# Norm weights, norm biases and a look-ahead mask of a decoder layer: loaded as rows and replicated over partitions by four matmuls

### What was edited?

- `c_ahead` is stored once (32 x 256) and loaded into 32 partitions that are free at the time; the RMS weights are loaded as one row. With `c_groups` (128 x 128, which adds up and spreads over the four groups of 32 partitions; it was a late load) they form `row_loads` on ScalarE's queue.
- After the transposes of the rotary key TensorE spreads both: `groups_m` rows 0 to 31 against the mask into `att0`, a row of ones against the RMS row into `att1`. ScalarE copies them to the old tiles.
- `ln_ffn_g` and `ln_ffn_b` are loaded by one DMA as 4 x 2 x 512. With a 4 x 128 matrix (`c_spread`, over the start of the tile `t_hid`) TensorE writes the spread weights and biases into `acc0` and `acc1` after the last of the `pq` work, and VectorE reads them there in the last LayerNorm.
- The eight broadcast loads of `late_loads` are gone: it has 5 loads where it had 12; ScalarE's queue has 5 where it had 4 behind `bias_loads`.

```diff
@@ BANK_USES
-    "att0": ["bias", "kc", "nsa0", "nsa1", "nsa2", "ct", "nsa3"]
+    "att0": ["bias", "ahead", "kc", "nsa0", "nsa1", "nsa2", "ct", "nsa3"]
-    "att1": ["kpet", "vc", "nsa0", "nsa1", "nsa2", "ct", "nsa3"]
+    "att1": ["kpet", "rms", "vc", "nsa0", "nsa1", "nsa2", "ct", "nsa3"]
@@ constants
+        "c_spread": np.repeat(np.eye(GRP, dtype=np.float32), TOK, 1),
-        "c_ahead": np.tile(ahead, (GRP, 1)),
+        "c_ahead": ahead,
@@ tiles
+        spread_m = hid[0:GRP, :, :, :].rearrange("p a h t -> p (a h t)")
-            [("ffn_g", [P, 512], F32), ("ffn_b", [P, 512], F32)])
+            [("ffn_rows", [GRP, 2, 512], F32)])
+        rms_row, ahead_own = c_nat[0:1, 0, :], c_t[0:TOK, 0, :]
@@ loads
-            (own_m[:, :], a["c_own"]), (rope_q[:, :, :], a["c_rope_q"]), (ahead[:, :], a["c_ahead"]),
-            (rms_g[:, :], a["kv_norm"].partition_broadcast(P))]
-        late_loads = [(keys_t[:, :, :], a["keys_t"]), (ln_t[:, :, :], a["ln_t"]), (groups_m[:, :], a["c_groups"]),
-                      (iota[:, :], a["c_iota"])]
-        for dst, name in ((ffn_g, "ln_ffn_g"), (ffn_b, "ln_ffn_b")):
-            for q in range(GRP):
-                late_loads.append((dst[TOK * q:TOK * (q + 1), :], a[name][512 * q:512 * (q + 1)].partition_broadcast(TOK)))
+            (own_m[:, :], a["c_own"]), (rope_q[:, :, :], a["c_rope_q"])]
+        row_loads = [(groups_m[:, :], a["c_groups"]), (ahead_own, a["c_ahead"]), (rms_row, a["kv_norm"])]
+        late_loads = [(keys_t[:, :, :], a["keys_t"]), (ln_t[:, :, :], a["ln_t"]), (iota[:, :], a["c_iota"]),
+                      (ffn_rows[:, :, :], a["ln_ffn"]), (spread_m, a["c_spread"])]
@@ TensorE, after the transposes of the rotary key
+            pe.wait_ge(cleared, 2)
+            pe.wait_ge(row_in, 16 * len(row_loads))
+            wait_empty("att0", "ahead")
+            pe.matmul(att[0][:, 0:T], groups_m[0:TOK, :], ahead_own, start=True, stop=True).then_inc(full["att0"], 1)
+            wait_empty("att1", "rms")
+            pe.matmul(att[1][:, :], ones[0:1, :], rms_row, start=True, stop=True).then_inc(full["att1"], 1)
@@ TensorE, before the sums over peer_v
+            last_two = sorted(("pq2", "pq3"), key=lambda name: lit(name) % 2)
+            for which, name in enumerate(last_two):
+                pe.wait_ge(acc_taken[which], lit(name) // 2 + 1)
+                mm = pe.matmul(acc[which][:, :], spread_m, ffn_rows[:, which, :], start=True, stop=True)
+            mm.then_inc(spread_ready, 1)
@@ ScalarE
+            for dst, src in row_loads:
+                act.dma_start(dst, src).then_inc(row_in, 16)
             take("att1", "kpet", flatten(kpe_t[:, :, :]))
+            take("att0", "ahead", ahead[:, :], T)
+            take("att1", "rms", rms_g[:, :])
@@ VectorE
+            wait_taken(dve, "att0", "ahead")
+            wait_taken(dve, "att1", "rms")
+            dve.wait_ge(spread_ready, 1)
-            chain.link(dve.tensor_tensor(res3[:, :], res3[:, :], ffn_g[:, :], ALU.mult))
+            chain.link(dve.tensor_tensor(res3[:, :], res3[:, :], acc[0][:, :], ALU.mult))
-            dve.scalar_tensor_tensor(res3[:, :], res3[:, :], inv3, ffn_b[:, :], op0=ALU.mult, op1=ALU.add).then_inc(normed, 1)
+            dve.scalar_tensor_tensor(res3[:, :], res3[:, :], inv3, acc[1][:, :], op0=ALU.mult, op1=ALU.add).then_inc(normed, 1)
```

More of the change, by code:

```diff
@@ L264, in layer_kernel @@
         kpe_raw = sb("kpe_raw", [P, TT, ROPE])
-        (kpe_rep, rope_tmp), (ffn_g, ffn_b) = overlay(
+        (kpe_rep, rope_tmp), (ffn_rows,) = overlay(
             "rope", 1024, [("kpe_rep", [P, 2, TT, GRP, HALF], F32), ("rope_tmp", [P, 4, P], F32)],
-            [("ffn_g", [P, 512], F32), ("ffn_b", [P, 512], F32)])
+            [("ffn_rows", [GRP, 2, 512], F32)])
         bias_row = sb("bias_row", [HEADS, ROW])
@@ L334, in layer_kernel @@
         bias_const, const_in, mid_in, late_in = sem("bias_const"), sem("const_in"), sem("mid_in"), sem("late_in")
+        row_in, spread_ready = sem("row_in"), sem("spread_ready")
         bias_out, bias_in = sem("bias_out"), sem("bias_in")
@@ L1344, in shared_arrays @@
         "stream": weight_stream(i), "x_all": rows_down(i["x"][0]), "mem_t": rows_down(i["mem"][0]),
-        "rel_bias": i["rel_bias"], "kv_norm": i["mla_kv_norm"][0], "w2": w2, "pe_t": pe, "ln_t": ln,
+        "rel_bias": i["rel_bias"], "kv_norm": i["mla_kv_norm"][0].reshape(1, KV_RANK), "w2": w2, "pe_t": pe, "ln_t": ln,
         "keys_t": i["peer_sub_keys"][0].transpose(2, 0, 1), "peer_u": i["peer_u"][0], "peer_v": i["peer_v"][0],
-        "ln_ffn_g": i["ln_ffn_g"][0], "ln_ffn_b": i["ln_ffn_b"][0],
+        "ln_ffn": np.stack([i[f"ln_ffn_{w}"][0].reshape(GRP, 512) for w in "gb"], 1),
     }
```

### What does the profiler show before the change?

How to read it: one execution, slowest core, us unless ns; L and a number is a source line. 1 busy time by engine, 2 the same in 40 slices (tenths; PEclk the granted TensorE clock), 3 DMA queues, 4 the chain that set the end, 5 groups by cost and what they waited for, 6 DMA issues and landing times.

```text
span 811.0 us, 7402 instructions; the slowest of 8 cores (807.2 to 811.0 us)
## 1 busy us (share of the span) xinstructions
PE 536.6 (66%) x3152; PEld 236.1 (29%) x3152; DVE 200.9 (25%) x471; ACT 55.9 (7%) x136; POOL 102.3 (13%) x87
## 2 busy tenths in 40 slices
PE   1999999789787764769778556585854042506135
PEld 1867753333332321247322001132422010000000
DVE  0101000320320110100000100144556955170531
ACT  0001000200311100100000000011112000000000
POOL 1000000011000000000000000000051578283000
PEclk9999999999887878789959665697765575555555
DMA  8999999999999999999999999999999999999992
GB/s 275 332 329 339 341 337 349 333 338 334 343 345 341 335 338 335 344 339 334 344 343 344 339 338 339 343 339 334 333 345 339 337 333 340 344 339 341 331 333 106
DMA packets 38478, 268.51 MB, mean 331 GB/s; under 512 B 5037, under 2 KB 5486, under 8 KB 6318
## 3 DMA queue, kind: packets, MB, share of 16 engines
q1 hardware_dynamic: 27936, 199.16, 72.5%
q0 software_dynamic: 9840, 68.42, 24.9%
q10 hardware_dynamic: 670, 0.47, 0.2%
HBM read 267.75 MB, written 0.28 MB: 331 GB/s over the span
## 4 chain that ended last, share of the span: by engine, by line
DMA 57%; PE 32%; DVE 5%; ACT 2%; SPq 1%; issue 1%; POOL 1%; POOLq 0%; DVEq 0%; ACTq 0%
DMA t_ring<-stream 33%; DMA t_ring<-peer_v,t_experts 16%; PE big L533 10%; PE big L546 10%; PE acc L498 5%; DMA t_ring_own<-stream 4%; DMA t_ring_x<-stream 4%; PE big L671 2%; DVE t_ring L1242 1%; SPq L440 1%; PE big L823 1%; PE acc L520 1%; PE fold L487 1%; DVE t_ring_x L1242 1%; POOL t_ring L1291 0%
## 5 line engine op out<-in xcount | busy, mean ns | idle before, releaser
L823 PE MATMUL big<-t_ring,t_diag 128*32 128x512 f32 x160 | 34.6, 967 | 114.5 <-DVE t_diag L1250 101.6
L1291 POOL DMA_INDIRECT t_ring<-peer_u,t_experts x20 | 31.4, 1571 | 428.3 <-PE acc L498 402.1
L498 PE MATMUL acc<-t_ring,t_x_own 128*32 128x512 f32 x432 | 63.4, 677 | 21.2 <-DMA t_ring<-stream 21.2
L976 DVE STREAM_TRANSPOSE t_partial<-acc 128x512 f32<-128x512 f32 (+1 forms) x37 | 25.9, 699 | 199.2 <-PE acc L498 180.3
L1242 DVE CUSTOM_DVE_ANT_0 t_ring<-t_ring,t_x_rep 128x2048 f32<-128x2048 f32 x20 | 45.7, 2290 | 63.3 <-DMA t_ring<-peer_u,t_experts 63.2
L533 PE MATMUL big<-t_x_all,t_ring 128*128 128x256 f32 x224 | 52.6, 395 | 0.1
L533 PEld LDWEIGHTS big<-t_x_all,t_ring 128*128 128x128 f32 x224 | 43.7, 198 | 9.4 <-issue 3.2
L823 PEld LDWEIGHTS big<-t_ring,t_diag 128*32 128x32 f32 x160 | 4.3, 134 | 142.4 <-DVE t_diag L1250 78.0
L546 PE MATMUL big<-t_ring,t_x_all 128*128 128x512 f32 x96 | 42.8, 599 | 0.0
L1291 POOL DMA_INDIRECT t_ring<-peer_v,t_experts x20 | 26.0, 1300 | 35.2 <-PE big L823 21.0
L498 PE MATMUL acc<-t_ring,t_y_sum 128*32 128x512 f32 x88 | 19.0, 951 | 13.2 <-DMA t_ring<-stream 12.3
(11 more groups left out here) (288 smaller groups left out, 593.6 us busy)
## 6 DMA issues: line engine op xcount, KB each, us to landing
t_ring<-stream SPq DMA_DIRECT2D x139, 1024.0 KB, 33.2
t_ring_x<-stream SPq DMA_DIRECT2D x18, 1024.0 KB, 33.3
t_ring_mem<-stream SPq DMA_DIRECT2D x14, 1024.0 KB, 33.0
t_ring_mid<-stream SPq DMA_DIRECT2D x4, 1024.0 KB, 29.4
t_ring_flat<-stream SPq DMA_DIRECT2D x4, 1024.0 KB, 33.5
t_ring_own<-stream SPq DMA_DIRECT2D x4, 1024.0 KB, 34.6
t_x_all<-x_all SPq DMA_DIRECT2D x1, 2048.0 KB, 10.4
t_mem_t<-mem_t SPq DMA_DIRECT2D x1, 2048.0 KB, 31.4
```

What stands on the lines that cost most here:

```text
L498: mm = pe.matmul(acc[lit(name) % 2][j * TOK:(j + 1) * TOK, :], tokens[:, GRP * m + j, :], w[:, j * 512:(j + 1) * 512], start=m == 0, stop= ...
L823: mm = pe.matmul(big[1][q * TOK:(q + 1) * TOK, :], diag[:, pair % 2, j, :], rows[:, q * 512:(q + 1) * 512], start=pair + j == 0, stop=pair ...
L976: dve.transpose(partial[:, n % 2, 0:cols], acc[n % 2][:, 0:cols]).then_inc(acc_taken[n % 2], 1)
L1291: pool.indirect_dma_start(place(unit), None, a["peer_" + table], bass.IndirectOffsetOnAxis(ap=experts[:, pair, j:j + 1], axis=0)).then_inc ...
```

### What were the times without the change?

| | |
|---|---|
| time, median of 3 runs | 814.97 us (814.14 to 815.79) |
| the profiled execution's own time | 812.92 us |
| its span, slowest core (core 2) | 811.0 us (cores: 807.2 to 811.0) |
| TensorE busy (matmul) | 536.6 us, 66% |
| VectorE / ScalarE / GpSimd busy | 200.9 / 55.9 / 102.3 us |
| moved by DMA | 268.51 MB, mean 331 GB/s |

### What was predicted before the run?

The DMA engines were taken to bound the kernel; 1.28 + 2.0 - 0.2 = 3.1 us less DMA time, all else 0, gave 814.97 - 3.1 = 811.9 us. Range 809.7 to 815.2 us; 67% for faster by over 0.2%.

### Faster or slower?

The kernel now needs 0.63% less time.

The changed kernel takes 811.26 us (median of 9 runs, 809.87 to 814.64) against 814.97 us (median of 9 runs of the kernel before, 814.14 to 822.62): 3.7 us less, where 3.1 less was forecast (811.9). The ratio is 0.9937, with a 95% interval of 0.9911 to 0.9962. The profiled execution took 809.87 us, 3.05 less than the one before, and its span 807.5, 3.5 less.

What follows compares the result with a forecast made beforehand.

Steps and rivals of the forecast that it cites:

- What bounds the kernel: From 2 to 794 us the 16 DMA engines bound the kernel, at about 340 GB/s.
- The bytes: Loads removed 0.917 MB, added 0.053 MB: net 0.864 MB less, 0.32% of 268.5 MB.
- Their price: Small loads priced by queue shares: 1.28 + 2.0 - 0.2 = 3.1 us less DMA time; low 2.5, high 5.1.
- The first two matmuls: After the rotary key's transposes, the heavy unit starts 1.5 us later; cost 0 on the path.
- cover: Eight units in flight, 25.7 us of landing time becoming about 24, hide TensorE's wait after the transposes.
- The upper bound of 3.3 us: Most the RMS row's matmul could delay the heavy unit: 2.7 us for 768 columns, with the wait 3.3.
- ScalarE, the queues, the last two matmuls, the tail: Two copies, load issue, 3.5 us of matmuls in 27.9 us idle, last LayerNorm reading PSUM: 0 each.
- The size: Whole change: 3.1 us less, median 811.9 us, 0.38% less than 814.97.
- The end that doesn't move with the mean: Rival, 23%: at the end the last DMA engine gains half the mean's gain, 1.5 us off, 813.5 us.
- The end that stretches: Rival, 8%, slower: the last engine falls further behind the mean; the 5.4 us idleness doubled gives 817.3 us.
- TensorE's stall: Rival, 2%: the wait after the transposes reaches the transfers; up to 3.3 us come back, 815.2 us.

Runs made afterwards that it cites:

- a set: Kernel before with the eight broadcast norm-row loads issued 16 times more, one set after another: 843.84 us, 30.0 more, 1.9 us a set.
- four runs: Changed kernel with 9 or 39 more RMS-row matmuls, 19 full matmuls, or the mask's matmul 39 times: 812.97, 863.54, 823.79, 838.76 us.
- the two later comparisons: The unaltered changed kernel measured again against the kernel before: 809.88 against 813.83 us (ratio 0.9929), then 821.81 against 825.45 us (ratio 0.9962).

### Why the prediction came out

**What bounds the kernel: right.** 8.39 MB put beside the stream at a time when no one waited for them cost 25.0 to 30.0 us. The chain of waits names heavy matmuls there, and making TensorE 13 us later cost 0.8.

**The bytes: right.** 0.86 MB less on the page, as summed.

**Their price: the sum holds, its reason was wrong.** The eight loads were put at 2.0 us and measured at 1.9 a set. The queues' shares after the change give 2.7 us in all against 3.1. But the step called the loads packets of 1 to 2 KB and said that these are dear. The pages show that the eight loads' data went in packets of 4 KB; the share read from the earlier trace rows mixed them with four others and with packets under 512 B, and the choice between size and repetition could not be made from it. Rows with their own addresses cost 25.0 us for what 340 GB/s would move in 24.7, and long ones 25.9. That the price per byte fitted the broadcast loads so well (30.0 against 25.0, a fifth more) is luck in part: the reason behind it is either the repeated row or the eight small transfers, and not the one given.

The step sided against the rule of the Trainium skill, "DMA: Bandwidth & Descriptors", Specifications, that line rate is reached from 512 B on. The trace agrees with it as far as it goes: rows of 2 KB moved at 22.5 GB/s per engine, rows of 4 KB at 22.7. No run here adds data packets between 512 B and 4 KB.

**The first two matmuls: price right, cover wrong.** 1.6 us behind the transposes against 1.5 forecast, and nothing of it seen in the time. The cover was taken as all 25 us in flight; four runs give about 15 to 16, counted at the fold after which SyncE issues again (lateness less price: 16.1 - 0.8 with a fold at 95.9 us, 67.1 - 51.3, 16.7 - 2.0, 33.5 - 17.0). The reason is in the timelines: the last transfer before the stall leaves at 70.5 us, and 25 us later the engines are empty, near 96 us; but the next one was due only at 79.9. The prediction counted the 25 us from the moment of the stall and left out the 9.5 us in which no place comes free even without one. The upper bound of 3.3 us rested on the matmul of 33 rows and was not reached: 0.69 and 1.12 us from the first start to the last end.

**ScalarE, the queues, the last two matmuls, the tail: right.** ScalarE is done at 73.4 us and is next needed at 80.3. The matmuls of L827 take 2.2 us from 620.0 us on, less than the 3.5 forecast, as the clock was not at the lower level all the time (0.91 in 620 to 622.3 us), and TensorE is next needed at 648.

**The size.** 3.7, 3.95 and 3.6 us in three comparisons, 3.1 forecast. In the profiled pair the mean over the cores fell by 2.6 us (809.3 to 806.8) and the slowest by 3.5: the cores' spans lay 3.8 us apart before and 2.0 after. In the two later comparisons the mean fell by 4.0 and 3.7, so chance among the cores isn't all of it. The prices from the runs (1.9 us measured for the eight loads, 0.9 for the RMS row taken at the same price per byte, 0.4 for the mask at 340 GB/s, less 0.2) sum to 3.0. Some 0.6 to 1.0 us of the gain has no shown cause.

**The rivals.** The end that doesn't move with the mean: out, the slowest core gained as much as the mean (3.95 us against 4.0, and 3.6 against 3.7). The end that stretches: the mean share in the last stretches fell off as before, only earlier.

```profile
790.00:792.00 2.00, 1.25 (x8) 0.16 (x8) 0.00 (x0) 0.00 (x0) 0.00 (x0) 0.77 0.79 274
792.00:794.00 2.00, 0.86 (x5) 0.20 (x8) 0.00 (x0) 0.00 (x0) 0.00 (x0) 0.50 0.50 209
794.00:796.00 2.00, 1.49 (x12) 0.20 (x8) 0.00 (x0) 0.00 (x0) 0.00 (x0) 0.50 0.35 147
796.00:798.00 2.00, 1.52 (x8) 0.00 (x0) 0.00 (x0) 0.00 (x0) 0.00 (x0) 0.50 0.11 45
```

The missing shares, 0.4 + 1.0 + 1.3 + 1.8 = 4.5 us to the last landing, were 5.4 in the earlier trace rows. TensorE's stall: out, for a stall this short; one of 13 us is the first whose price shows.

### What carries over to other kernels?

Where the DMA engines are busy in every slice, each byte counts wherever it is moved, also in loads that nobody waits for; a chain of waits full of matmuls doesn't contradict that while units are in flight. Replicating a row over partitions by loads costs DMA time for every copy, and in the form used here, eight loads of 32 copies, a fifth more per byte than loads of own rows; a matmul with ones costs TensorE about a microsecond, which was free here. Before trusting a cover, count it from the last transfer that was issued, and subtract the time until the next place would have come free anyway. And before blaming small packets, count them on the page: rows of 2 KB can travel in packets of 4 KB.

### What did the runs show of the hardware?

- TensorE's granted clock fell to the lower level (0.5, 1.2 GHz) under matmuls of 1 or 32 rows, though the engine was busy without a gap; under matmuls of 128 rows at the same place it stayed at 1.00 (2.4 GHz). With the two matmuls of the change alone it was still 1.00 in 71 to 140 us of the profiled execution. Busy time alone doesn't tell what the clock will do.
- A float32 matmul of 1 row and 512 columns does not cost TensorE less than one of 128 rows: 1.05 us from its start to the next matmul's at clock 1.00 (71.68 to 72.73), where 19 of 128 rows took 0.87 us each (16.57 us from 71.86).
- Loads of 64 KB in which 32 partitions read the same 2 KB moved 18.1 GB/s per engine, loads of 256 KB with own rows 22.5, on GpSimd's queue beside the stream. Repetition and the size of a load were not parted.
- Rows of 2 KB, own or repeated, went on GpSimd's queue in data packets of 4 KB (2048 packets more for 8.39 MB), and each transfer added 16 packets under 512 B.
